# Joins in another order, and both norms ahead of the second mixer taken together

**Trace summary.** The page is one execution under the profiler, slowest core; times in us unless marked ns, Lnnn a source line. Parts: engine busy times, 40 slices in busy tenths (PEclk is TensorE's granted clock), DMA queues, the critical chain, the costliest instruction groups (busy, mean ns, idle before and its releaser), DMA issues.

```text
span 1408.7 us, 17661 instructions
## 1 busy us (share of the span) xinstructions
PE 1335.9 (95%) x6207; PEld 1082.7 (77%) x6207; DVE 944.4 (67%) x1122; ACT 643.6 (46%) x845; POOL 149.4 (11%) x215
## 2 busy tenths in 40 slices
PE   5999999799999999999998899999899999999997
PEld 2678887688888788887786678887687777788885
DVE  4788887878887788886566375465586566464442
ACT  2443344544444533345466543345555654543341
POOL 3100001201010100100240100001017000000000
PEclk9999999999999999999999899999999999999999
DMA  9999885599895699864543385555346434465540
GB/s 329 335 350 329 304 308 199 208 303 333 305 315 175 237 313 309 309 220 133 159 145 97 118 292 175 189 179 170 115 138 229 155 134 134 137 205 194 193 154 30
DMA packets 179910, 304.82 MB, mean 216 GB/s; under 512 B 8516, under 2 KB 122580, under 8 KB 179592
## 3 DMA queue, kind: packets, MB, share of 16 engines
q1 hardware_dynamic: 159272, 224.62, 47.6%
q0 software_dynamic: 20576, 79.37, 16.1%
HBM read 302.91 MB, written 1.05 MB: 216 GB/s over the span
## 4 chain that ended last, share of the span: by engine, by line
PE 43%; ACT 4%; DVE 3%; issue 1%; POOL 1%; POOLq 0%; DVEq 0%; ACTq 0%
PE ps L496 13%; PE ps L498 13%; PE ps L497 13%; ACT whi L1270 2%; DVE wlo L1858 1%; PE ps L939 1%; ACT ps L1343 1%; PE ps L577 0%; PE ps L919 0%; ACT xn L1372 0%; DVE xres L2144 0%; DVE xn L2141 0%; DVE ntlo L2179 0%; PE ps L650 0%; ACT xn L1352 0%
## 5 line engine op out<-in xcount | busy, mean ns | idle before, releaser
L1858 DVE TENSOR_TENSOR wlo<-raw,whi 128x2048 fp32r<-128x2048 f32 x212 | 481.7, 2295 | 88.7 <-ACT whi L1270 86.0
L496 PE MATMUL ps<-whi,nthi 128*128 128x512 f32 (+1 forms) x1264 | 509.7, 403 | 9.0 <-DVE ntlo L2179 6.6
L498 PE MATMUL ps<-whi,ntlo 128*128 128x512 f32 (+1 forms) x1264 | 496.3, 393 | 0.0
L497 PE MATMUL ps<-wlo,nthi 128*128 128x512 f32 (+1 forms) x1264 | 495.4, 392 | 0.0
L1270 ACT ACTIVATE whi<-raw 128x2048 fp32r<-128x2048 f32 x212 | 397.4, 1909 | 75.7 <-DMA raw<-in_ffn_w_gu 30.1
L496 PEld LDWEIGHTS ps<-whi,nthi 128*128 128x128 f32 x1264 | 240.7, 190 | 58.1 <-issue 7.9
L498 PEld LDWEIGHTS ps<-whi,ntlo 128*128 128x128 f32 x1264 | 240.1, 190 | 51.9
L497 PEld LDWEIGHTS ps<-wlo,nthi 128*128 128x128 f32 x1264 | 241.1, 191 | 46.0
L1899 DVE SCALAR_TENSOR_TENSOR arena<-arena,cact 128x512 f32<-128x512 f32 x238 | 178.8, 751 | 10.3 <-DMA arena<-in_mod_w 2.6
L496 PE MATMUL ps<-whi,hthi 128*128 128x512 f32 x440 | 173.8, 395 | 5.9 <-DVE htlo L1949 4.5
L498 PE MATMUL ps<-whi,htlo 128*128 128x512 f32 x440 | 172.1, 391 | 0.0
(11 more groups left out here) (256 smaller groups left out, 855.8 us busy)
## 6 DMA issues: line engine op xcount, KB each, us to landing
raw<-in_ffn_w_gu SPq DMA_DIRECT2D x176, 512.0 KB, 5.2
arena<-in_mod_w POOLq DMA_DIRECT2D x72, 1024.0 KB, 6.7
raw<-in_ffn_w_down SPq DMA_DIRECT2D x88, 512.0 KB, 5.5
raw<-in_w_in SPq DMA_DIRECT2D x44, 512.0 KB, 4.6
raw<-in_w_gate_up SPq DMA_DIRECT2D x44, 512.0 KB, 4.9
raw<-in_diff_w_qkv SPq DMA_DIRECT2D x24, 512.0 KB, 4.6
raw<-in_w_down SPq DMA_DIRECT2D x22, 512.0 KB, 6.0
raw<-in_diff_w_o SPq DMA_DIRECT2D x8, 512.0 KB, 4.1
```

The lines of the kernel that those rows point to most:

```text
L496: pe.matmul(o, hi, wh, start=start, stop=False)
L497: pe.matmul(o, hi, wl, start=False, stop=False)
L498: return pe.matmul(o, lo, wh, start=False, stop=stop)
L1858: v.tensor_tensor(wlo[:, s * PIECE:(s + 1) * PIECE], raw[:, r * PIECE:(r + 1) * PIECE], hi, ALU.subtract).then_inc(w_lo, 1)
```

**Timings so far.**

| what | us |
|---|---|
| median of 3 runs (1414.89 to 1416.19) | 1416.14 |
| the profiled execution: span (its own time is not in the records; the median above stands for it) | 1408.7 |
| TensorE matmuls busy (95%) | 1335.9 |
| VectorE busy (67%) | 944.4 |
| ScalarE busy (46%) | 643.6 |
| GpSimd busy (11%) | 149.4 |
| mean granted TensorE clock, share of full speed | 0.985 |

**Computes.**

```python
def rms_norm(x, g):
    xf = x.astype(jnp.float32)
    y = xf * lax.rsqrt(jnp.mean(xf * xf, axis=-1, keepdims=True) + EPS)
    return (y * g.astype(jnp.float32)).astype(x.dtype)

# first_block, for each of two layers:
    h = modulate(rms_norm(x, norm_g[i, 0]), sh0, sc0)
    x = x + 0.5 * g0 * swiglu(h, ffn_w_gu[i, 0], ffn_w_down[i, 0])
    h = modulate(rms_norm(x, norm_g[i, 1]), sh1, sc1)
    x = x + g1 * mixer(h)            # pooling in layer 0, differential attention in layer 1
    h = modulate(rms_norm(x, norm_g[i, 2]), sh2, sc2)
    x = x + 0.5 * g2 * swiglu(h, ffn_w_gu[i, 1], ffn_w_down[i, 1])
    ...
    return rms_norm(x, final_g)

# second_block, one layer:
    u = rms_norm_2(h, norm_mix_g[l])     # h is what first_block returned
    z = u @ w_in[l]
    ...
    h = h + merged @ w_out[l]
    u = rms_norm_2(h, norm_ffn_g[l])
    h = h + (jax.nn.silu(g) * up) @ w_down[l]
    return rms_norm_2(h, norm_final_g)
```

**Change tried.** The joins are reordered on TensorE, ScalarE and VectorE: at the end of every feed-forward stage a down block is cut in two halves around a transpose, the transposes of the second row block come half a weight block later in the feed-forward heads and at the second mixer, and weight splits move to other places. At the second mixer, VectorE multiplies x by the first norm's weights into `xn`, ScalarE squares both x and that product, and GpSimd makes one factor per row from both sums; the first norm's weights go into the columns, and x itself is normalized later, in the mixer. The row of weights is loaded earlier, and one more small load of columns is made at the start.

```diff
-            def down_block(w, par, t, start, stop):
+            def down_block(w, par, t, start, stop, halves=(0, 1)):
 
                 wh, wl = w
-                for h in range(2):
+                for h in halves:
...
-            def first_blocks(first, between=None):
+            def first_blocks(first, between=None, late=False):
...
-                    mm.then_inc(filled[(A, B)[b]], 1)
-                    if b == 0:
-                        turn_join((1,))
+                        if h == 1:
+                            mm.then_inc(filled[(A, B)[b]], 1)
+                        if (b, h) == ((1, 0) if late else (0, 1)):
+                            turn_join((1,))
...
                 mm.then_inc(filled[A], 1)
-                turn_join((1,))
                 o = bank(B)
                 for h in range(2):
                     w1.append(views())
                     mm = block_half(o, 0, h, w1[h])
                     if h == 0:
                         turn_one(0, A)
+                        turn_join((1,))
...
-                if f in (1, 2):
+                if f in (1, 2, 3):
                     turn_join((0,))
+                down_block(d9, 1, 1, False, False, halves=(0,))
                 turn_one(1, B)
-                down_block(d9, 1, 1, False, False).then_inc(w_used, 1)
-                if f == 3:
-                    turn_join((0,))
+                down_block(d9, 1, 1, False, False, halves=(1,)).then_inc(w_used, 1)
...
-                first_blocks(first, first_convolved)
+                first_blocks(first, first_convolved, late=True)
...
+            def gained_squares(t):
+
+                act.wait_ge(sq_done, n.seen("squares"))
+                act.wait_ge(z_ready, t + 1)
+                junk = ps[:, 2 * t:2 * t + 2, :].rearrange("p b n -> p (b n)")
+                nc.scalar.activation(junk, xnt[:, t, :], ACT.Square, scale=D ** -0.5, accum_out=ssg[:, t:t + 1]).then_inc(zq_done, 1)
+
+            def scaled_rows(t, two_norms=False):
+
+                n.next("norms")
+                if two_norms:
+                    act.wait_ge(rboth_done, t + 1)
+                else:
+                    act.wait_ge(rstd_done, 2 * TB + n.seen("norms"))
+                r = rboth if two_norms else rstd
                 for h in range(2):
                     c = slice(h * BLK, (h + 1) * BLK)
-                    nc.scalar.activation(xnt[:, t, c], x[:, t, c], ACT.Copy, scale=rstd[:, t:t + 1]).then_inc(xs_ready, 1)
-
-            def join(g_cols, shift, splits, squared=1, tail=None):
+                    nc.scalar.activation(xnt[:, t, c], x[:, t, c], ACT.Copy, scale=r[:, t:t + 1]).then_inc(xs_ready, 1)
...
+                    second_half(0, j, g_cols, shift)
                     one_hi(0, 1)
-                second_half(0, j, g_cols, shift)
-                if tail is not None and squared == 1:
-                    one_hi(0, 1)
+                    x_hi(0, j)
+                    split(splits[1])
+                else:
+                    split(splits[1])
+                    second_half(0, j, g_cols, shift)
+                    x_hi(0, j)
+                split(splits[2])
+                squares(1)
+                split(splits[3])
+                scaled_rows(1)
+                return j
+
+            def final_join(g_cols, tail):
+
+                j = n.next("join").at
+                squares(0)
+                gained_squares(0)
+                split(1)
+                scaled_rows(0, two_norms=True)
+                gated_half(1, full_at(B, tail + 1))
+                second_half(0, j, g_cols, None)
+                one_hi(0, 1)
                 x_hi(0, j)
-                split(splits[2])
-                for _ in range(squared):
-                    squares(1)
-                last = min(splits[3], 1)
-                split(splits[3] - last)
-                scaled_rows(1, squared)
-                split(last)
+                split(2)
+                squares(1)
+                gained_squares(1)
+                scaled_rows(1, two_norms=True)
+                split(1)
                 return j
...
                 gated_half(0, full(A))
+                split(1)
+                one_hi(0, 0)
                 second_half(1, j, g_cols, shift)
                 x_hi(1, j)
-                one_hi(0, 0)
...
-            j = join(*norm, (2, 1, 1, 0), squared=2, tail=at)
+            norm = scol, None
+            j = final_join(norm[0], at)
...
+                split(1)
+                one_lo(0, 0)
                 first_half(1, j, g_cols, shift)
-                split(1)
-                one_lo(0, 0)
...
+            def gained(t):
 
                 dve.wait_ge(x_ready, n.seen("x"))
                 if t == 0:
                     dve.wait_ge(row_landed, 16)
-                dve.wait_ge(rstd_done, n.next("rstd").at + 1)
-                v.scalar_tensor_tensor(x[:, t, :], x[:, t, :], rstd[:, t:t + 1], row, ALU.mult, ALU.mult)\
-                 .then_inc(x_ready, 1)
-                n.next("x")
+                v.tensor_tensor(xnt[:, t, :], x[:, t, :], row, ALU.mult).then_inc(z_ready, 1)
+
+            def normalized(t):
+
+                v.scalar_tensor_tensor(x[:, t, :], x[:, t, :], rstd[:, t:t + 1], row, ALU.mult, ALU.mult).then_inc(x_normed, 1)
...
+            def final_join(g_cols, last):
+
+                j = n.next("join").at
+                own.link(v.tensor_tensor(scol[:, :], g_cols, cols[:, C_FINAL:C_FINAL + KT], ALU.mult))
+                own.wait()
+                v.engine_nop().then_inc(g_ready, 1)
+                joined(0, last)
+                gained(0)
+                dve.wait_ge(rboth_done, 1)
+                split(1)
+                n.next("rstd")
+                n.next(B)
+                product(1, B)
+                first_half(0, j, scol[:, :], None)
+                one_lo(0, 1)
+                x_lo(0)
+                joined(1, last)
+                gained(1)
+                split(1)
+                n.next("rstd")
+                return j, (scol[:, :], None)
...
+                dve.wait_ge(rstd_done, n.seen("rstd"))
+                split(1)
                 first_half(1, j, *cols_)
-                split(1)
                 x_lo(1)
+                normalized(0)
+                normalized(1)
...
+            def rms_of(t, turn=True, two_norms=False):
+                r = n.next("rstd").at
+                pool.wait_ge(sq_done, r + 1)
+                g.tensor_scalar(ss[:, t:t + 1], ss[:, t:t + 1], 1.0 / D, EPS, ALU.mult, ALU.add)\
+                 .then_inc(rstd_v, 1)
+                pool.wait_ge(rstd_v, r + 1)
+                if two_norms:
+                    pool.wait_ge(zq_done, t + 1)
+                    g.tensor_scalar(ssg[:, t:t + 1], ss[:, t:t + 1], EPS, ssg[:, t:t + 1], ALU.mult, ALU.add)\
+                     .then_inc(rboth_v, 1)
+                    pool.wait_ge(rboth_v, t + 1)
+                    g.tensor_tensor(rboth[:, t:t + 1], ssg[:, t:t + 1], power[:, 0:1], ALU.pow)\
+                     .then_inc(rboth_done, 1)
+                g.tensor_tensor(rstd[:, t:t + 1], ss[:, t:t + 1], power[:, 0:1], ALU.pow)\
+                 .then_inc(rstd_done, 1)
```

More of the change, by code:

```diff
@@ L150, in build @@
         ones = sb("ones", P)
-        cols = sb("cols", 112)
+        cols = sb("cols", 120)
         modb = sb("modb", 2 * NMOD * KT)
@@ L156, in build @@
         ss = sb("ss", 2)
+        ssg = sb("ssg", 2)
         rstd = sb("rstd", 2)
+        rboth = sb("rboth", 2)
         rdiag = sb("rdiag", TB * P)
@@ L167, in build @@
         htl = htlo[:, :].rearrange("p (b k s) -> p b k s", b=2, k=2)
-        C_NORM, C_C, C_MIX, C_FFN, C_CONV, C_POOL = 0, 48, 56, 64, 72, 104
-        NROWS = 112
+        C_NORM, C_C, C_MIX, C_FFN, C_CONV, C_POOL, C_FINAL = 0, 48, 56, 64, 72, 104, 112
+        NROWS = 120
         def norm_col(layer, j):
@@ L284, in build @@
         x_ready, x_step, sq_done, rstd_v, rstd_done = sem("x_ready"), sem("x_step"), sem("sq_done"), sem("rstd_v"), sem("rstd_done")
+        z_ready, zq_done, rboth_v, rboth_done = sem("z_ready"), sem("zq_done"), sem("rboth_v"), sem("rboth_done")
+        x_normed = sem("x_normed")
         rdiag_ready, xs_ready, nt_hi, nt_lo = sem("rdiag_ready"), sem("xs_ready"), sem("nt_hi"), sem("nt_lo")
@@ L458, in _ @@
             sp.dma_start(prow[104:112, :], d["pool_scale"].rearrange("(k p) -> k p", p=P)).then_inc(prm_landed, 16)
+            sp.dma_start(prow[112:120, :], d["final_g"].rearrange("(k p) -> k p", p=P)).then_inc(prm_landed, 16)
             for l in range(2):
@@ L1237, in _ @@
             own_chunk(0, 1)
-            pe.wait_ge(prm_landed, 16 * 8)
+            pe.wait_ge(prm_landed, 16 * 9)
             pe.wait_ge(ident_landed, 16)
@@ L1363, in x_hi, with join @@
                                          ACT.Copy).then_inc(nt_hi, 1)
[L1365 to L1369, removed]
+            def gained_squares(t):
[10 more added lines that the diff above has]
+                r = rboth if two_norms else rstd
```

(84 more changed lines are left out.)

**Forecast.** TensorE was taken to bound the kernel, busy 1335.9 of 1408.7 us, with only gaps and low clock to win. 9.6 us at the mixer plus 6.9 elsewhere, 16.5, less 1.5, gave 15 us: 1401 us, range 1395 to 1409.

**Outcome.** The kernel now needs 1.6% less time.

| | before | after |
|---|---|---|
| median us (range, runs beside each other) | 1415.52 (1410.42 to 1416.19, 4) | 1390.60 (1388.13 to 1391.18, 4) |
| ratio, 95% interval | | 0.9835 [0.9812, 0.9858] |
| profiled execution: span (own time) us | 1408.7 (not recorded) | 1386.5 (1388.13) |
| TensorE matmuls busy us | 1335.9 | 1328.2 |
| mean granted clock | 0.985 | 0.988 |

The account below looks back on a forecast made before the run.

Parts of the forecast that it names:

- The mixer's join: Second mixer: waits of 3.7 and 3.5 us and the low clock behind them close but for 0.8 us, giving 9.6 us.
- The change takes one round out of that chain and moves the transposes: Second mixer: one round less of squares, GpSimd and normalization, with row transposes moved, closes both gaps but for 0.8 us.
- The other joins: Joins outside the second mixer: waits of 3.4, 1.2 and 3.5 us go, 1.2 us returns at the attention; 6.9 us.
- the hidden low part's wait: Joins outside the second mixer: TensorE's wait for the hidden low part, 3.4 us in two places, was to go.
- The 1.5 us taken off for new gaps downstream: Downstream of the joins: gaps that reappear were to cost 1.5 us of the 16.5 us.
- the rival: Behind the mixer's join: VectorE's later normalizations delay weight pieces and convolution, TensorE idles; about 1420 us, chance of slower 0.04.

**Why the prediction was right in kind and too small.**

The main cause of the gain is that TensorE no longer waits at the joins and that its clock no longer falls behind the two waits at the second mixer's join. With the mixer's join changed alone the kernel took 1402.98 us against 1412.43 (ratio 0.9927), with all other joins changed alone 1399.76 us (0.9901); the product, 0.9829, agrees within the intervals with the whole change's 0.9835. The prediction named this mechanism, gave 15 us (1401 us, at least 1395) and was too small: 1390.60 us was measured.

**The mixer's join: 9.6 us forecast, 9.6 measured around the two waits.** The forecast took two waits of 3.7 and 3.5 us and the clock behind them, 3.2 us, less 0.8 us for a weight piece that comes late. Matmuls 4300 to 4430 (numbered in order of time, from start to start), which hold both waits, took 38.62 us before and 29.02 after, and 29.03 with this join changed alone. What stays is that late weight piece: TensorE starts two matmuls 1.04 us apart, 0.8 more than the 0.23 that is usual. The two profiles differ by another 1.6 us at this join, in a third stretch at 1.2 GHz, some 17 us behind the second wait: matmuls 4430 to 4500 took 12.84 us before and 11.27 after. That part is not shown to be the change's. It stands at a group of 32 matmuls of 128x8, of 3.63 us; with the mixer's join changed alone, and so with no long wait ahead, the clock was down there for longer (14.29 us), and in the kernel with the new orders everywhere else but the down blocks whole, where both waits stand, it was not down (11.23).

**"The change takes one round out of that chain and moves the transposes": neither half alone closed the waits.** With the one factor but TensorE's old order the same matmuls won 2.9 of the 9.6 us: waits of 1.5, 2.0 and 2.4 us were left, and the clock fell behind the last (0.60 over 4 us). With the new order and two rounds they won 5.8 us: waits of 1.6 and 2.9 us were left, and the clock stayed at full speed behind both. These shares come from one profile each, and the times of the two kernels (1393.26 and 1393.89 us) do not tell them apart. Timelines of ScalarE and VectorE for block 1 show the shorter chain; before, squares, VectorE's normalization, squares and scaled rows:

```profile
999.79 1.03 ACT L1343 ACTIVATE ps<-xres 128x1024 f32<-128x1024 f32 x1 [1.43 <-DVE xres L2144]
...
1003.26 1.03 ACT L1343 ACTIVATE ps<-xres 128x1024 f32<-128x1024 f32 x1 [2.32 <-DVE xres L2157]
...
1005.34 1.33 ACT L1372 ACTIVATE xn<-xres,rstd 128x512 f32<-128x512 f32 x2 [0.94 <-POOL rstd L2752]
...
1001.94 1.28 DVE L2157 SCALAR_TENSOR_TENSOR xres<-xres,rstd,arena 128x1024 f32<-128x1024 f32 x1 [2.19 <-POOL rstd L2752]
```

After, the second squares start 1.31 us behind the first instead of 3.47, on the product of x and the weights:

```profile
984.35 1.03 ACT L1348 ACTIVATE ps<-xres 128x1024 f32<-128x1024 f32 x1 [1.61 <-DVE xres L2178]
...
985.66 1.03 ACT L1375 ACTIVATE ps<-xn 128x1024 f32<-128x1024 f32 x1 [0.17 <-DVE xn L2190]
...
988.85 1.34 ACT L1387 ACTIVATE xn<-xres,rboth 128x512 f32<-128x512 f32 x2 [2.04 <-POOL rboth L2807]
...
984.35 1.23 DVE L2190 TENSOR_TENSOR xn<-xres,arena 128x1024 f32<-128x1024 f32 x1
985.49 2.28 DVE L1890 TENSOR_TENSOR wlo<-raw,whi 128x2048 fp32r<-128x2048 f32 x1
```

The scaled rows themselves come only 1.05 us sooner: 5.55 us behind the first squares before, 4.50 after, of which GpSimd's first operation takes 2.24 (last section). The later transposes cover the rest.

**The other joins: 6.9 us forecast, 10.6 measured in the profile of after and 12.1 with these joins changed alone. This is the step that failed.** Two of its sizes were too small. First, three places were not in the sum at all: the second feed-forward's head (0.90 us), the join ahead of the fifth (1.23) and the end of the last one (1.20), 3.3 us; the waits that it was worked out from lay between 445 and 820 us. Second, the listed waits were taken as the price: the join ahead of the third stage had 1.9, 1.2 and 0.3 us and gave 4.56, the one ahead of the attention was put at 1.8 and gave 2.44, 1.8 us more together. A listed wait begins at the modelled end of a matmul, 0.39 us behind its start, while the next could have started 0.23 us behind it; a wait listed as 1.9 us is 2.28 us from start to start, 2.05 lost, and the next matmul follows after 0.34 us instead of 0.23. Priced like this, the vanished waits come to 3.9 of the 4.56 us and 2.3 of the 2.44; the rest stays open.

The fourth stage's join was put at 1.8 us, and there the size was right but not safe. The rows' wait of 1.2 us went, but the product's grew from 0.6 to 2.2 us, as ScalarE makes the product behind the rows and a function-table load of 1.28 us:

```profile
795.78 1.34 ACT L1387 ACTIVATE xn<-xres,rstd 128x512 f32<-128x512 f32 x2 [0.95 <-POOL rstd L2809]
797.13 1.28 ACT L1309 ACT_TABLE_LOAD   x1
798.43 0.38 ACT L1309 ACTIVATE arena<-ps 128x256 f32<-128x256 f32 x1
```

In the profile of after the clock fell behind that wait, the matmuls there started 0.43 us apart instead of 0.23, and matmuls 3440 to 4000 gained only 0.29 us (131.97). In the four other profiled kernels with the new order there it did not fall, and they took 130.3 to 130.4 us, against 132.2 to 132.3 in the three with the old one.

**Which edit did it at these joins.** The forecast put the hidden low part's wait down to the reordering as a whole. With the down block cut in two and nothing else, that wait was 5.0 us, against 3.4 before, the joins won nothing (102.17 us against 102.09 ahead of the attention), and the kernel took 1411.15 us against 1414.39, 1.2 us of it at the end. With the new orders but the block whole, it took 1403.59 us, the wait was gone, and the joins ahead of the third stage and the attention kept 4.02 and 2.16 us. So it is the order on ScalarE, the hidden part ahead of the weight pieces, together with the later row transposes, which were not tried apart; the cut adds 0.5 and 0.3 us, and 1.2 at the end.

**The 1.5 us taken off for new gaps downstream** did not come behind the mixer's join. Apart from the late weight piece, the two normalizations that VectorE does later (at 995.26 to 997.74 us) and its two multiplies made TensorE wait nowhere: matmuls 4430 to 4500, beside the normalizations, took 11.27 us, and 11.23 in a kernel that has none there and whose clock was up as well; matmuls 4500 to 4800 took 66.01 us before and 65.93 after, and 4800 to 5170 73.28 and 73.27. So the rival, slower by idle time behind the normalizations, did not occur.

**What goes with the clock and not with the change.** The attention's 4.44 us and the start's +2.65 us are of this kind. The attention's matmuls took 97.3 us with no low clock in after and in the kernel with the cut alone, and 101.8 us with 10.2 us of it in before and in the kernel with the new orders but no cut. The start, with its earlier load of the weights' row, took 146.1 us in after with 10.2 us of low clock; a kernel without that load, with only the other joins changed, took 145.7 us with as much. The mixer's +1.18 us, at the end of its stretch, stands also in a kernel without the late normalizations (+1.15). Why the clock falls there in one profile and not in another is left open.

**What to carry to other kernels.**

Price a wait by the distance between the starts of the matmuls around it, less the usual distance. Count a stretch of low clock as a change's gain only where other kernels, with the wait and without it, agree: one 1.6 us stretch at the mixer did not pass this. When a join is reordered, go through every stage that runs the same helper, the last one too. Moving cover on one engine helps only if the engine that is waited for has its order changed as well: with the down block cut in two on TensorE alone, the joins won nothing.

**What the runs showed of the hardware.**

The same program spreads with the granted clock: runs of before lay between 1408.98 us (mean clock 0.986) and 1416.49 us (0.980), and those of the kernel with the mixer's join alone between 1398.25 (0.987) and 1407.78 (0.981). The length of a wait alone did not decide whether the clock fell. It fell behind a wait of 2.4 us in the kernel with the one factor and TensorE's old order (0.60 over 4 us), and behind one of 2.2 us at the fourth join of after, where waits of 2.1 us in three other kernels were followed by no fall; it stayed up behind one of 2.9 us in the kernel with the new order and two rounds (1.00 over 4 us). And in six of eight profiles it was down at the 32 matmuls of 128x8, in one of them with no long wait ahead.

GpSimd's smallest operation can take longer than a wait: the scaling of one column of 128 took 0.19 us for block 0 of after, and 2.24 us for block 1, where VectorE's subtraction of 128x2048 ran from 985.49 to 987.77 us:

```profile
970.84 0.19 POOL L2799 TENSOR_SCALAR ss<-ss 128x1 f32<-128x1 f32 x1 [41.04 <-ACT ps L1348]
...
985.59 2.24 POOL L2799 TENSOR_SCALAR ss<-ss 128x1 f32<-128x1 f32 x1 [11.90 <-ACT ps L1348]
```

It ended 0.06 us behind the subtraction. The same operation at 452.00 us, begun under such a subtraction as well, took 0.97 us and ended 0.05 us behind it. The Trainium skill, "SBUF — State Buffer", section "SBUF: two separate sides", says that VectorE and GpSimd share a pair of ports as an exclusive lock, which a VectorE instruction with two SBUF inputs holds for its whole length against a GpSimd operation that reads SBUF; the trace agrees, with 2.24 us against 0.19. For block 0 the changed program waits for the factor before it lets VectorE start a weight piece; for block 1 it does not, and the later transposes hide it. Whether the order of block 0 would pay there was not tried.
